# Hybrid decoder step on one core: small transfers issued by SP, gate products as 64 by 64 tiles, pieces of a head in other slots

## The chip, the cores and the metric

One Trainium2 chip, one of its cores. A core has TensorE (PE in the profile), VectorE (DVE), ScalarE (ACT), GpSimd (POOL), SyncE (SP) and 16 DMA engines; each engine works through its own instructions in order and waits for the others on semaphores. The metric is the device time of one execution in microseconds.

## The reference

One step of a decoder layer. 16 meta tokens and 2048 prompt tokens, and 32 sample tokens (8 sequences of 4) with their states, pass through

```python
u = rmsnorm(x, ln_mix) @ w_in                     # six parts of 512 columns
xc = conv4(xa)                                    # causal, 4 taps
r  = sigmoid(blockdiag(w_ra) xc + b_ra)           # 8 heads of 64 channels
ig = sigmoid(blockdiag(w_rx) xc + b_rx)
a  = exp(-8 r softplus(-lam));  h = scan(a h + sqrt(1 - a**2) ig xc)
y_a = h * gelu(ga)                                # RG-LRU group
S  = f S + k v^T;  o = q S                        # HGRN2 group, 4 heads of 128 x 128
y_b = rmsnorm(o) * gn * silu(gb)
x += concat(y_a, y_b) @ w_out
x += relu(rmsnorm(x, ln_mlp) @ w_up)**2 @ w_down
y  = rmsnorm(x, ln_final)
```

in float32. The final states are outputs too.

## The kernel before

Tokens are columns. They go in two passes: `p=0` has 1024 tokens in two tiles of 512, `p=1` has 1072 in three tiles of 358, 358 and 356, the samples among them. Every weight product is three fp32r matmuls (`products`, L481 to L483): high part of weights by high and by low part of the activations, low part of weights by high part. The weights come in 96 blocks of 128 output columns: 20 for the heads (V, G, XA, F, Q of each of four heads), 4 for GA, 8 for the output projection, 64 for the MLP. In the first pass SP loads a block, ACT rounds it (`w_hi`), VectorE (L1438) or POOL (L436) subtracts (`w_lo`), and SP keeps both in DRAM; the second pass loads them back through POOL's queue (L448, L449).

`schedule(p)` (L151) writes the order out by hand. An iteration has the five blocks of head i (the last one the four GA blocks); each block, token tile and half of the contraction is a slot of 12 matmuls: 20 slots per iteration in the first pass (block V is 0 to 3, G 4 to 7, XA 8 to 11, F 12 to 15, Q 16 to 19), 30 in the second. After a slot's matmuls come pieces, mostly of the head before, at slots given by tables, and all engines issue the pieces in the same order. The pieces are: `VT`, `KT` transposes; `D` and `L1` to `L7`, the levels of the decayed attention (D also multiplies q and f on VectorE); `U`, the products that update the state, followed on VectorE by a chain of seven updates `s_in` (L1254); `O`, the head's output, which on TensorE waits for the last of them; `R` and `N`, its norm (N is ACT's `s_in<-aux,o_ss`); `OT`, transposes of that; `Y`, times the output gate on VectorE; `GATE`, the gate products on TensorE (L628) with sigmoid, Exp and Tanh on ACT; `GA` and `GB`, the RG-LRU arithmetic up to the scan, with the square root between them on ACT in GA; `RS`, the norm of the input at the start of a pass; `NF`, `FN`, `FY`, the final norm and the stores of the first pass, which run inside the second; `TURN`, the rounding of the projection's input.

On VectorE a slot begins, at the first slot of a block of the first pass, with the next block's `w_lo`; then the finished unit is read out of its bank (L1340), and after the second XA tile the convolution runs (L1372 to L1380); then the slot's pieces follow. On ACT a slot begins with the rounding of the next block; then the unit's function, then pieces. Main products use four PSUM banks in turn, pieces use another four, numbered by `number_aux`.

The projection starts with `SIDE` units on the first six of eight input blocks (`EARLY`) and finishes them later; `turn` rounds the last blocks' input on ACT and VectorE (L1189). At the end of the second pass the last two output blocks run tile by tile (`FINAL_ORDER`), the sum of squares of a tile comes in the middle of the next unit, and `finish_tile` inverts (L1122) and scales (L1132) a tile before SP stores it.

Of the kernel before, what the change touches and what calls it, by code (L numbers as in the profile page):

```python
# [29 lines left out]
P = 128  # L30
# [5 lines left out]
HEADS = 4  # L36
# [27 lines left out]
SIDE = 4  # L64
# [21 lines left out]
def y_no(p, t, n):  # L86
# [7 lines left out]
               + [(m, t) for t in range(NT[1]) for m in (KB - 2, KB - 1)]]  # L94
# [37 lines left out]
def s_at(p, i, name):  # L132
# [18 lines left out]
def schedule(p):  # L151

    out = []
    for i in range(HEADS + 1):
        blks = [5 * i + b for b in range(5)] if i < HEADS else [GA0 + c for c in range(4)]
        s = 0
        for blk in blks:
            for t in range(NT[p]):
                for half in range(2):
# [5 lines left out]
                    if i >= 1 and s in SLOTS[p]:  # L165
                        pieces.append((SLOTS[p][s], i - 1))
                    if i < HEADS and s == GATE_SLOT[p]:
                        pieces.append(("GATE", i))
# [11 lines left out]
def aux_uses(p, name):  # L180

    if name in ("FN", "FY", "R", "N", "Y", "GA", "GB", "TURN"):
        return 0
    if name in ("RS", "N2", "NF"):
        return NT[p]
    if name == "GATE":
        return 2 * NT[p]
# [22 lines left out]
AUX = number_aux()  # L210


def build(nc, ins, outs):
# [6 lines left out]
    with ExitStack() as ctx:  # L220
# [26 lines left out]
        w_ra = sb("w_ra", [P, 4, P])  # L247
        w_rx = sb("w_rx", [P, 4, P])
# [134 lines left out]

        def rows(c):
# [6 lines left out]
        def _(sync):  # L391
# [10 lines left out]

            load(0, 0)
# [6 lines left out]
            sync.dma_start(w_ra[:, :, :], wra_d).then_inc(const_in, 16)  # L410
            sync.dma_start(w_rx[:, :, :], wrx_d).then_inc(const_in, 16)
# [5 lines left out]
            for j in range(2):  # L417
                sync.wait_ge(w_ready, BLOCKS - 1 + j)
                keep(BLOCKS - 2 + j, j)
            for t, (c0, w) in enumerate(KEPT[1]):  # L420
# [5 lines left out]
        def _(pool):  # L426
# [13 lines left out]
            for j in range(2):  # L440
                split(j, j)
# [22 lines left out]
        def _(pe):  # L464
# [40 lines left out]
            def piece(p, name, i):  # L505
# [10 lines left out]
                elif name == "VT":  # L516
                    if n == 0:
                        pe.wait_ge(const_in, 16 * 3)
# [102 lines left out]
                elif name == "GATE":  # L621
                    if n == 0:
                        pe.wait_ge(const_in, 16 * 3)
# [1027 lines left out]
```

## Time and profile before

| | |
|---|---|
| median of 3 runs | 2451.21 us (2449.23 to 2453.65) |
| profiled execution | 2453.71 us, span 2451.8 us |
| mean granted TensorE clock | 0.988 of full speed |
| busy share of the span | TensorE 97%, VectorE 38%, ACT 26%, POOL 12% |
| DMA | 284.39 MB, mean 116 GB/s |

The span runs from the first to the last instruction. A row of a timeline gives the start and the duration of an instruction, or of a run of equal ones (xN), and in brackets how long its engine stood idle before it and for whom. A row of the waits adds such idle times up. A row of windows gives the busy time of each engine in a stretch, and under PEclk the clock that TensorE was granted, as a share of full speed.

### The profile page before, as it was taken

What the parts mean: (1) busy time and instruction counts of PE and PEld (TensorE: products, weight loads), DVE (VectorE), ACT (ScalarE), POOL (GpSimd) and SP (SyncE); (2) the same over time, 40 slices, a digit from 0 to 9 for tenths busy, and PEclk for the clock granted to TensorE, in tenths of its full rate; (3) what the DMA queues carried; (4) which work ended last, traced back from release to release, by engine and by line L of the source; (5) the groups of instructions that cost most, each with busy time, mean ns of one, the idle gap of its engine ahead of it and who ended that gap; (6) DMA issues with size and microseconds to landing.
All of it is one profiled execution on the core that took longest, in us unless ns stands there. A gap on an engine that the chain in (4) does not pass through costs nothing.

```text
span 2451.8 us, 38616 instructions
## 1 busy us (share of the span) xinstructions
PE 2385.6 (97%) x15850; PEld 2140.7 (87%) x15850; DVE 937.6 (38%) x1593; ACT 645.6 (26%) x1207; POOL 287.1 (12%) x276
## 2 busy tenths in 40 slices
PE   7999998999999999999999999999999999999996
PEld 5777776888888888888898899999999999999996
DVE  6766664421121121223775665544212212211224
ACT  5345343331131121222334234422201201200211
POOL 0000002222122221222000000000001000010000
PEclk9999998999999999999999999999999999999998
DMA  5332324344434444454432222332222322222223
GB/s 200 106 112 100 107 96 175 133 155 147 153 132 153 141 141 154 134 200 156 126 109 70 70 70 87 120 122 86 86 86 89 99 87 86 86 90 98 86 86 106
DMA packets 88178, 284.39 MB, mean 116 GB/s; under 512 B 15872, under 2 KB 19072, under 8 KB 88064
## 3 DMA queue, kind: packets, MB, share of 16 engines
q1 hardware_dynamic: 46512, 158.09, 18.7%
q0 software_dynamic: 27648, 100.68, 12.3%
q10 hardware_dynamic: 13904, 23.95, 2.8%
q8 instruction: 90, 1.47, 0.2%
q14 instruction: 24, 0.20, 0.0%
HBM read 171.06 MB, written 111.62 MB: 115 GB/s over the span
## 4 chain that ended last, share of the span: by engine, by line
PE 87%; DVE 7%; issue 3%; ACT 2%; ACTq 1%; DMA 0%; POOL 0%; DVEq 0%; POOLq 0%
PE bank L481 27%; PE bank L483 27%; PE bank L482 27%; PE aux L628 1%; PE aux L548 1%; DVE a_lo L1197 1%; DVE xc L1380 1%; ACT s_in L737 1%; PE aux L577 1%; PE aux L600 1%; PE aux L599 1%; ACT w_hi L737 0%; DVE xy L1306 0%; DVE rs L1141 0%; DVE xy L1132 0%
## 5 line engine op out<-in xcount | busy, mean ns | idle before, releaser
L481 PE MATMUL bank<-a_hi,w_hi 128*128 128x358 f32 (+3 forms) x2560 | 924.1, 361 | 32.1 <-DVE a_lo L1197 11.3
L482 PE MATMUL bank<-a_lo,w_hi 128*128 128x358 f32 (+3 forms) x2560 | 907.2, 354 | 0.0
L483 PE MATMUL bank<-a_hi,w_lo 128*128 128x358 f32 (+3 forms) x2560 | 907.2, 354 | 0.0
L481 PEld LDWEIGHTS bank<-a_hi,w_hi 128*128 128x128 f32 x2560 | 486.3, 190 | 84.5 <-POOL w_lo L436 19.0
L483 PEld LDWEIGHTS bank<-a_hi,w_lo 128*128 128x128 f32 x2560 | 486.9, 190 | 43.6
L482 PEld LDWEIGHTS bank<-a_lo,w_hi 128*128 128x128 f32 x2560 | 486.8, 190 | 42.7 <-issue 1.5
L481 PE MATMUL bank<-b_hi,w_hi 128*128 128x358 f32 (+3 forms) x1280 | 450.2, 352 | 0.0
L482 PE MATMUL bank<-b_lo,w_hi 128*128 128x358 f32 (+3 forms) x1280 | 449.2, 351 | 0.0
L483 PE MATMUL bank<-b_hi,w_lo 128*128 128x358 f32 (+3 forms) x1280 | 449.0, 351 | 0.0
L1508 DVE TENSOR_TENSOR xy<-xy,bank 128x356 f32 (+6 forms) x160 | 94.0, 588 | 556.1 <-PE bank L483 556.1
L737 ACT ACTIVATE a_hi<-tmp 128x356 f32 (+5 forms) x160 | 88.3, 552 | 817.3 <-DVE tmp L1498 817.3
L436 POOL TENSOR_TENSOR w_lo<-w_st,w_hi 128x1024 fp32r<-128x1024 f32 x74 | 183.8, 2484 | 975.8 <-ACT w_hi L737 975.8
L483 PEld LDWEIGHTS bank<-b_hi,w_lo 128*128 128x128 f32 x1280 | 240.8, 188 | 20.7
L482 PEld LDWEIGHTS bank<-b_lo,w_hi 128*128 128x128 f32 x1280 | 240.3, 188 | 20.7 <-issue 0.2
L481 PEld LDWEIGHTS bank<-b_hi,w_hi 128*128 128x128 f32 x1280 | 240.3, 188 | 19.9 <-issue 0.2
L1498 DVE SCALAR_TENSOR_TENSOR tmp<-bank,rs 128x356 f32<-128x356 f32 (+2 forms) x160 | 94.6, 591 | 332.1 <-PE bank L483 331.2
L448 POOL DMA_DIRECT2D w_hi<-kept_hi x96 | 50.9, 530 | 1139.2 <-PE bank L483 1139.2
L737 ACT ACTIVATE w_hi<-w_st 128x1024 fp32r<-128x1024 f32 x96 | 100.8, 1050 | 276.5 <-PE bank L483 267.9
L1501 DVE TENSOR_TENSOR a_lo<-tmp,a_hi 128x356 f32 (+5 forms) x160 | 95.1, 595 | 197.9 <-ACT tmp L737 197.9
L737 ACT ACTIVATE tmp<-tmp 128x356 f32<-128x356 f32 (+2 forms) x160 | 85.7, 536 | 0.0
L737 ACT ACTIVATE tmp<-xy 128x496 f32<-128x496 f32 (+2 forms) x75 | 40.8, 544 | 147.3 <-DVE xy L1508 147.1
L737 ACT ACT_TABLE_LOAD x57 | 73.1, 1283 | 6.5 <-issue 5.5
(166 smaller groups left out, 1407.5 us busy)
## 6 DMA issues: line engine op xcount, KB each, us to landing
w_st<-in_wall SPq DMA_DIRECT2D x96, 512.0 KB, 4.1
kept_hi<-w_hi SPq DMA_DIRECT2D x96, 512.0 KB, 4.9
kept_lo<-w_lo SPq DMA_DIRECT2D x96, 512.0 KB, 5.7
w_hi<-kept_hi POOLq DMA_DIRECT2D x96, 512.0 KB, 3.8
w_lo<-kept_lo POOLq DMA_DIRECT2D x96, 512.0 KB, 4.6
xs<-in_xT ACTq DMA_DIRECT2D x8, 536.0 KB, 7.7
xy<-in_xT ACTq DMA_DIRECT2D x8, 536.0 KB, 8.3
xy<-in_xT ACTq DMA_DIRECT2D x8, 512.0 KB, 8.2
```

The source lines that it names most:

```text
L436: pool.tensor_tensor(w_lo[:, slot, :], w_st[:, slot, :], w_hi[:, slot, :].bitcast(F32), ALU.subtract).then_inc(w_ready, 1)
L448: pool.dma_start(w_hi[:, slot, :], kept_hi[m]).then_inc(w_again[slot], 16)
L481: pe.matmul(ps, wh, xh, start=(j == 0), stop=False)
L482: pe.matmul(ps, wh, xl, start=False, stop=False)
L483: mm = pe.matmul(ps, wl, xh, start=False, stop=(j == 7))
L548: mm = pe.matmul(ps[s0:s0 + w, HALF * c:HALF * (c + 1)], k[:, at:at + w], right_halves(q, at, w, x), start=True, stop=True)
L577: mm = pe.matmul(ps[:, j * P:(j + 1) * P], k_tok[0:r_, c + j, :], v_tok[0:r_, c + j, :], start=True, stop=True)
L599: pe.matmul(out, q[:, lo_:hi_], s_in[:, c + j, :], start=True, stop=False)
L737: return nc.scalar.activation(out, in_, func, **kw)
L1498: stt(z, bank[lu % 4][:, 0:w], 0.0, rs[:, c0:c0 + w], ALU.max, ALU.mult).then_inc(bank_free[lu % 4], 1)
L1501: tt(a_lo[:, 4 * qd + j, c0:c0 + w], z, a_hi[:, 4 * qd + j, c0:c0 + w].bitcast(F32), ALU.subtract).then_inc(h_ready, 1)
L1508: tt(x, x, bank[lu % 4][:, 0:w], ALU.add).then_inc(bank_free[lu % 4], 1)
```

## The change

Small transfers (masks, sample states, states out, the stores of y of the first pass, the residual reload of the second) move from ACT's queue to SP's. The block-diagonal gate weights become one tensor `w_gate` of four 64 by 64 blocks, and each of a token tile's two products becomes two 64 by 64 products; those of one gate write the two halves of one bank, those of the other gate cross over, so that `ig` is turned back by two half sigmoids. In the second pass the third token tile's gates are a piece of their own, GATE2. Pieces move: in the first pass L1 to N are one slot later, OT and Y are both at 16, GATE at 15; in the second OT and Y at 25, GATE at 23 and 24, GA at 28. The square root becomes a piece GS in slot 0 of the next iteration. RS of the first pass is at 6, the first pass's final norm three slots later. The `w_lo` of blocks 2 to 4 moves from VectorE to POOL. The projection of the first pass has three early units instead of four, and ACT rounds block 25 before it turns the last tile. At the end two units of the last block come before the third tile's. The core of the diff, in the file's order (tables, SP, POOL, TensorE, ACT, VectorE):

```diff
-SIDE = 4
+SIDE = [3, 4]
+DVE_FIRST = 5
-               + [(m, t) for t in range(NT[1]) for m in (KB - 2, KB - 1)]]
+               + [(KB - 2, 0), (KB - 2, 1), (KB - 1, 0), (KB - 1, 1), (KB - 2, 2), (KB - 1, 2)]]
+SUM_AT = {(KB - 1, 1): 0, (KB - 2, 2): 1}
...
-SLOTS = [dict(zip(range(16), PIECES)),
-         dict(zip([0, 4, 5, 6, 8, 9, 10, 12, 13, 14, 15, 16, 18, 19, 21, 22], PIECES))]
-GATE_SLOT = [16, 24]
-GATE_A_SLOT, GATE_B_SLOT = [18, 27], [0, 1]
+AT = [[0, 1] + list(range(3, 15)) + [16, 16],
+      [0, 4, 5, 6, 8, 9, 10, 12, 13, 14, 15, 16, 18, 19, 25, 25]]
+AT_LAST = [AT[0][:-2] + [15, 15], AT[1][:-2] + [22, 23]]
+GATE_SLOTS = [{15: "GATE"}, {23: "GATE", 24: "GATE2"}]
+GATE_TILES = [{"GATE": [0, 1]}, {"GATE": [0, 1], "GATE2": [2]}]
+GATE_A_SLOT, GATE_ROOT_SLOT, GATE_B_SLOT = [18, 28], [0, 0], [0, 1]
...
-RS_SLOT = [7, 1]
-
-FINAL_SLOTS = {6: ("NF", 0), 7: ("FN", 0), 8: ("FN", 1), **{10 + b: ("FY", b) for b in range(8)}}
+RS_SLOT = [6, 1]
+
+FINAL_SLOTS = {9: ("NF", 0), 10: ("FN", 0), 11: ("FN", 1), **{13 + b: ("FY", b) for b in range(8)}}
...
             sync.dma_start(ident[:, :], ident_d).then_inc(const_in, 16)
-            sync.dma_start(w_ra[:, :, :], wra_d).then_inc(const_in, 16)
-            sync.dma_start(w_rx[:, :, :], wrx_d).then_inc(const_in, 16)
+            for h in range(2):
+                r_, o_ = gate_half(h), gate_half(1 - h)
+                sync.dma_start(w_gate[r_, :, r_], wra_d[r_, :, r_]).then_inc(const_in, 16)
+                sync.dma_start(w_gate[r_, :, o_], wrx_d[r_, :, r_]).then_inc(const_in, 16)
+                sync.dma_start(b_rx_turned[o_, :], par_d[r_, PC["b_rx"]:PC["b_rx"] + 4]).then_inc(const_in, 16)
+            load_small(0)
...
+            sync.wait_ge(unit_done, unit_no(0, BLOCKS - KB, 0))
+            load_small(1)
+            sync.wait_ge(x_acc, 2 * KB)
+            sync.wait_ge(x_ready, tile_no(1, NT[1] - 1, KB - 1))
+            load_state(0)
+            for b in range(KB):
+                sync.wait_ge(y_out, b + 1)
+                sync.dma_start(y_d[b, :, META:TH[0]], xy[:, b, META:TH[0]]).then_inc(stored, 16)
+            for i in range(HEADS):
+                for s in (3, 4):
+                    drained(sync, AUX[(1, "U", i)] + s)
+                sync.dma_start(ssn_d[i], tmp[:, :, :]).then_inc(s_store, 16)
...
-            for j in range(2):
-                split(j, j)
+            for n in range(DVE_FIRST):
+                split(n % 2, n)
...
-                    for t, (c0, w) in enumerate(TILES[p]):
-                        for g, wt in enumerate((w_ra, w_rx)):
-                            ps = open_bank(a + 2 * t + g)
-                            pe.matmul(ps[:, 0:w], wt[:, i, :], xc[:, c0:c0 + w], start=True,
-                                      stop=True).then_inc(aux_done, 1)
+                    for t in GATE_TILES[p][name]:
+                        c0, w = TILES[p][t]
+                        for g in range(2):
+                            ps = open_bank(gate_aux(p, i, t) + g)
+                            for h in range(2):
+                                r_, o_ = gate_half(h), gate_half(h ^ g)
+                                mm = pe.matmul(ps[o_, 0:w], w_gate[r_, i, o_], xc[r_, c0:c0 + w], start=True,
+                                               stop=True)
+                            mm.then_inc(aux_done, 1)
...
+                    for t in GATE_TILES[p][name]:
+                        c0, w = TILES[p][t]
+                        u = gate_aux(p, i, t)
+                        filled(act, u)
+                        fn(ta[:, c0:c0 + w], aux[u % 4][:, 0:w], ACT.Sigmoid,
+                           bias=col("b_ra", i)).then_inc(aux_free[u % 4], 1)
+                        u += 1
+                        filled(act, u)
+                        for h in range(2):
+                            r_, o_ = gate_half(h), gate_half(1 - h)
+                            ins = fn(ig[r_, c0:c0 + w], aux[u % 4][o_, 0:w], ACT.Sigmoid, bias=b_rx_turned[o_, i:i + 1])
+                        ins.then_inc(aux_free[u % 4], 1)
+                    if t < NT[p] - 1:
+                        return
...
-                elif name == "GA":
+                elif name == "GS":
                     act.wait_ge(rg_step, rg_at(p, i, "v"))
                     fn(ea[:, 0:TH[p]], ea[:, 0:TH[p]], ACT.Sqrt, scale=-1.0).then_inc(rg_act, 1)
...
-                load_small(p)
-                if p:
-                    load_state(0)
...
-                turn(p, NT[p] - 1, range(EARLY))
                 if p == 0:
                     round_weights(OUT0 + 1)
+                turn(p, NT[p] - 1, range(EARLY))
...
-                    if p == 0 and 0 < blk < OUT0 - 1 and t == 0 and half == 0:
+                    if p == 0 and DVE_FIRST - 1 <= blk < OUT0 - 1 and t == 0 and half == 0:
...
             for m, t in FINAL_ORDER[1]:
                 last_sum(m, t)
-                if t and m == KB - 2:
-                    finish_tile(t - 1, range(3))
-                elif t and m == KB - 1:
-                    finish_tile(t - 1, range(3, KB))
+                if (m, t) == (KB - 1, 1):
+                    finish_tile(0, range(5))
+                elif (m, t) == (KB - 2, 2):
+                    finish_tile(0, range(5, KB))
+            finish_tile(1, range(KB))
             finish_tile(NT[1] - 1, range(KB))
```

## Rows read from the trace of the kernel before

**Rows 1.** waits of TensorE over the whole span: engine, line waited for: us, times, longest us

```profile
PE aux L619 <- ACT s_in L737: 9.3, 13, 2.3
PE bank L481 <- POOL w_lo L436: 7.1, 2, 4.0
PE bank L481 <- DVE v L1340: 6.2, 1, 6.2
PE aux L498 <- ACT rs L737: 5.1, 1, 5.1
...
PE bank L481 <- DMA w_lo<-kept_lo: 3.8, 1, 3.8
...
PE bank L481 <- DVE a_lo L1189: 1.8, 2, 1.1
```

**Rows 2.** busy time by stretch: its length, busy us and instructions per engine, PEclk, DMA share

```profile
386.20:393.00 6.80, 5.83 (x14) 4.80 (x15) 0.00 (x0) 0.00 (x0) 0.92 (x1) 0.50 1.02 390
1314.60:1318.00 3.40, 3.40 (x12) 3.40 (x13) 0.66 (x2) 0.00 (x0) 0.00 (x0) 0.50 0.02 5
1750.00:1800.00 50.00, 50.00 (x308) 50.00 (x307) 9.88 (x19) 4.56 (x11) 4.22 (x8) 1.00 0.25 85
```

**Rows 3.** timeline, start of the first pass: start us, us, engine, line, operation, idle before

```profile
36.77 1.06 ACT L737 ACTIVATE w_hi<-w_st 128x1024 fp32r<-128x1024 f32 x1 [5.33 <-issue]
...
39.10 3.35 DVE L1122 RECIPROCAL rs<-rs 128x512 f32<-128x512 f32 x1
...
43.31 0.76 PE L481 MATMUL bank<-a_hi,w_hi 128*128 128x512 f32 x1 [6.17 <-DVE v L1340]
...
69.98 0.50 PE L481 MATMUL bank<-a_hi,w_hi 128*128 128x512 f32 x1 [1.98 <-DVE w_lo L1438]
```

**Rows 4.** timeline of POOL, projection of the first pass

```profile
381.04 6.08 POOL L436 TENSOR_TENSOR w_lo<-w_st,w_hi 128x1024 fp32r<-128x1024 f32 x1 [12.42 <-ACT w_hi L737]
405.35 2.35 POOL L436 TENSOR_TENSOR w_lo<-w_st,w_hi 128x1024 fp32r<-128x1024 f32 x1 [18.24 <-ACT w_hi L737]
```

**Rows 5.** timelines of TensorE and VectorE, second head iteration, first pass

```profile
125.86 1.95 PE L577 MATMUL aux<-v_tok,k_tok 128*128 128x128 f32 x16
...
130.42 0.38 PE L599 MATMUL aux<-s_in,q 128*128 128x128 f32 x2
...
126.95 3.07 DVE L1254 SCALAR_TENSOR_TENSOR s_in<-s_in,f,aux 128x128 f32<-128x128 f32 x7 [3.32 <-PE aux L577]
...
130.62 0.69 DVE L1340 TENSOR_TENSOR xpad<-bank,rs 128x512 f32<-128x512 f32 x1
...
132.46 3.92 DVE L1380 SCALAR_TENSOR_TENSOR xc<-xpad,par,xc 128x1024 f32<-128x1024 f32 x3
```

**Rows 6.** timelines of ACT and VectorE, gate of the second iteration

```profile
150.90 0.69 ACT L737 ACTIVATE ta<-aux,par 128x512 f32<-128x512 f32 x1 [0.88 <-PE aux L628]
...
156.46 1.14 ACT L737 ACTIVATE ta<-ta,sp 128x1024 f32<-128x1024 f32 x1
...
156.27 0.69 DVE L1340 TENSOR_TENSOR q<-bank,rs 128x512 f32<-128x512 f32 x1 [4.75 <-PE bank L483]
```

**Rows 7.** gate products in the chain that ended last, and one level in TensorE's timeline

```profile
73.01 3.43 PE aux L628 x8
...
1235.86 3.60 PE aux L628 x12
...
118.26 0.69 PE L554 MATMUL aux<-q,k 128*64 128x64 f32 x16
```

**Rows 8.** timeline of ACT, start of the second pass

```profile
1192.20 4.22 ACTq L797 DMA_DIRECT2D s_smp<-in_state  x1
```

**Rows 9.** timeline of TensorE, OT of the first head, second pass

```profile
1312.61 0.66 PE L619 MATMUL aux<-ident,s_in 128*128 128x128 f32 x4 [1.96 <-ACT s_in L737]
```

**Rows 10.** timeline of VectorE, end of the program

```profile
2442.42 2.37 DVE L1122 RECIPROCAL gate<-gate 128x356 f32<-128x356 f32 x1
2444.83 4.09 DVE L1132 SCALAR_TENSOR_TENSOR xy<-xy,par,gate 128x356 f32<-128x356 f32 x8
```

More of the change, by code:

```diff
@@ L164, in schedule @@
                         pieces.append(("RS", 0))
[L165 to L168, printed above, removed]
+                    if i >= 1 and s == GATE_ROOT_SLOT[p]:
+                        pieces.append(("GS", i - 1))
+                    if i >= 1:
+                        at = (AT if i < HEADS else AT_LAST)[p]
+                        pieces += [(name, i - 1) for name, slot in zip(PIECES, at) if slot == s]
+                    if i < HEADS and s in GATE_SLOTS[p]:
+                        pieces.append((GATE_SLOTS[p][s], i))
                     if i < HEADS and s == GATE_A_SLOT[p]:
@@ L180, in aux_uses @@
 def aux_uses(p, name):
[L182 removed]
+    if name in ("FN", "FY", "R", "N", "Y", "GA", "GS", "GB", "TURN"):
         return 0
@@ L185, in aux_uses @@
         return NT[p]
-    if name == "GATE":
-        return 2 * NT[p]
+    if name in ("GATE", "GATE2"):
+        return 2 * len(GATE_TILES[p][name])
     if name == "D" or name[0] == "L":
@@ L210, with gate_aux @@
 AUX = number_aux()
+def gate_aux(p, i, t):
+    name = "GATE" if t < 2 else "GATE2"
+    return AUX[(p, name, i)] + 2 * (t % 2)
 def build(nc, ins, outs):
@@ L401, in load_x0, with load_small, load_state @@
                 sync.dma_start(xs[:, b, c0:c0 + w], xT[b, :, c0:c0 + w]).then_inc((x_in2 if t else x_in)[b], 16)
+            def load_small(p):
+                for b in range(P // BLK):
+                    r_ = slice(BLK * b, BLK * (b + 1))
+                    sync.dma_start(mask[r_, 0:BLK], mask_d[0:BLK, 0:BLK]).then_inc(smp_in, 16)
+                    sync.dma_start(mask[r_, BLK:].rearrange("p (l j) -> p l j", j=HALF),
+                                  mask_d[0:BLK, P:P + 64 * (DIRECT - 1)].rearrange(
+                                      "p (l j) -> p l j", j=64)[:, :, 0:HALF]).then_inc(smp_in, 16)
+                if p == 0:
+                    return
+                for g, (s0, w) in enumerate(blocks(NCH)):
+                    sync.dma_start(smask[s0:s0 + w, :], smask_d[s0:s0 + w, SGRP * g:SGRP * (g + 1)]).then_inc(smp_in, 16)
+                sync.dma_start(h0[:, :, :], h0_d).then_inc(smp_in, 16)
+                sync.dma_start(spad[:, :, :, 0:TAPS - 1], cs_d).then_inc(smp_in, 16)
+            def load_state(i):
+                sync.dma_start(s_smp[:, :, :], ss_d[i]).then_inc(s_load, 16)
             load(0, 0)
@@ L648, in _ @@
                     for name, i in pieces:
-                        if name not in ("FN", "FY", "R", "N", "Y", "GA", "GB", "TURN"):
+                        if name not in ("FN", "FY", "R", "N", "Y", "GA", "GS", "GB", "TURN"):
                             piece(p, name, i)
@@ L657, in _ @@
                 units = [(m, t) for m in range(KB) for t in range(nt)]
-                for m, t in units[:SIDE]:
+                for m, t in units[:SIDE[p]]:
                     if t == 0:
@@ L662, in _ @@
                     out_unit(m, t, range(EARLY))
-                for m, t in units[:SIDE]:
+                for m, t in units[:SIDE[p]]:
                     out_unit(m, t, range(EARLY, KB))
-                for m, t in units[SIDE:]:
+                for m, t in units[SIDE[p]:]:
                     if t == 0:
@@ L920, in piece @@
                     turn(p, i, range(EARLY))
-                elif name == "GATE":
+                elif name in ("GATE", "GATE2"):
+                    if n == 0:
+                        act.wait_ge(const_in, 16 * 7)
                     if i > 0:
@@ L1284, in piece @@
                 elif name == "GA":
-                    a = AUX[(p, "GATE", i)]
                     dve.wait_ge(rg_act, 2 * n + 1)
@@ L1463, in _ @@
                     for name, i in pieces:
-                        if name not in ("RS", "NF", "GATE"):
+                        if name not in ("RS", "NF", "GATE", "GATE2", "GS"):
                             piece(p, name, i)
```

90 lines of the change are left out of this document (33 added, 57 removed).

## The prediction

> **What bounds the kernel now.** I read the busy shares first, then TensorE's waits, then the clock by stretches, then the timeline around each wait. TensorE is busy 97% of the span, so another engine matters only where TensorE stands behind it. The table of waits [rows 1] says where: 9.3 us for ACT's s_in (the normalised head output that OT transposes), 7.1 for POOL's w_lo, 6.2 for the first v, 5.1 for rs at the start of the second pass, 3.8 for a weight reload at the end, 1.8 for the projection's a_lo. [...] In the 3.4 us of the stretch at 1314.6 it issued 12 products instead of 21: 1.5 us lost. After the waits of over 3 us the loss is 2.5 to 3. The change aims at nearly every one of these waits. What has to be asked is what its new slots make late.
>
> The sum is made against the profiled execution, 2453.7 us (2.5 over the median of 2451.2); its differences are applied to the median.
>
> **1. First pass, start: -8.9.** ACT spends 33.0 to 36.7 issuing eight mask transfers (the idle "issue" before w_hi [rows 3]); then come w_hi, the rs square roots, a 3.35 us reciprocal on VectorE, v, and TensorE at 43.31 [rows 3]. With the transfers on SP and RS one slot earlier: TensorE's sums at 33.0, when the squares are ready; ACT's w_hi to 34.1, first root to 34.7, reciprocal to 38.15, v to 38.85, TensorE at 38.95: 4.4 earlier. Its idle time falls from 6.2 to about 1.5, so I also drop the half clock after it (2.5). The wait of 2.0 at 69.98 for VectorE's w_lo [rows 3] goes, as POOL does that subtraction. SP's 12 extra transfers, at .48 each, delay the load of block 2 by some 6 us at most, which is not needed before 33; a POOL split takes 2.35 [rows 4] with 11 us per block, so both are costed at nothing. If VectorE slowed the POOL split of block 2 as at 381.04 (6.08), TensorE would get it 1.3 late.
>
> **2. First pass, U and O one slot later: +22.2.** This is the step that speaks against the change. The recurrence of the state is seven dependent updates on VectorE, 3.07 us, after U's products [rows 5]. Before, they are through when O begins at 130.42, and right there the second XA tile arrives: VectorE reads it out (.69) and convolves it until 136.38 [rows 5]. Now U is at slot 11, and VectorE's order in that slot is read-out, convolution, then U. From the end of slot 11's products: VectorE convolves until +6.0, updates until +9.1, TensorE hears of it at +9.25. TensorE itself needs U's products and one slot, 125.86 to 130.42 = 4.56, and then waits in O for all seven. That is 4.7 us idle, long enough for the half clock, 2.7: 7.4 for each of the three iterations that have both a U and an XA (the fourth U has no convolution, and in the second pass U stays ahead of it). 3 x 7.4 = 22.2. Nothing excludes that the clock stays up: low end 14.1.
>
> **3. First pass, gates ahead of the next rounding: +3.0.** With GATE at slot 15, its six sigmoids, Exp and Tanh stand in ACT's queue before w_hi of the next block at slot 16. The four sigmoids to the end of Tanh took 150.90 to 157.6 [rows 6], 6.7; VectorE's w_lo waits for that w_hi, and Y, Q's read-out and the gate arithmetic queue behind it. So VectorE is about 7 late where it had 4.75 idle before Q [rows 6]: 2.3 to be passed on, and the gate root, now at slot 0 of the next iteration, adds its table load to the chain before D. I take 1.2 of waiting in D and 1.5 more than now in L1 per iteration. Against it, TensorE's own gate products get shorter by 1.7 (part 5), and OT's and KT's small waits (.8) go. Per iteration +1.2 +1.5 -1.7 -.8 = +.2, four times +.8, and in the first iteration block 5's w_lo, 1.45 late, and the OT saving that is not there, .8: +3.0. Bounds: -7 (no wait at all) to +20 (each wait also takes the clock).
>
> **4. Projection of the first pass: -5.4.** POOL's w_lo of the next block took 6.08 instead of 2.35 because VectorE ran its subtractions at the same time [rows 4]; the next came late because ACT rounded it after the tile's own work. These are the waits of 3.1 and 4.0 [rows 1], and both have a half clock behind them [rows 2]. Three early units put ACT's turn before the second; with some 8.1 us needed against 8.2 of cover it is just gone: 4.0 + 2.7 = -6.7. The first stays, as POOL still meets VectorE: 0 to +1.7 because Y comes one slot later; I take +1.3. Bounds -13 and +3.
>
> **5. Gate products, second pass: -5.0.** A gate's six products take 3.60, .60 each [rows 7]; in the first pass four take 3.43. A 64 by 64 tile product streams as many columns, so the price depends on how many run together, and no row shows this form. The nearest row is a level with 128 by 64 tiles: 16 passes in .69 [rows 7], two column halves at once. If all four run at once, a token tile costs .60 (.86 in the first pass) in place of 1.20 (1.72): 3 x .60 + .55 for entering and leaving the mode twice = 2.35, -1.25 a head, four heads -5.0. Bounds: two at once, +.55 a head, +2; one after another, 7.2 + .55, +4.15 a head, +16.6. The extra sigmoid per tile (half the partitions, same columns, .6) is on ACT beside products. The third tile's gates in slot 24 hold up only Exp, wanted four slots later.
>
> **6. Second pass, start: -7.9.** ACT issues 13 transfers, the last alone 4.22 [rows 8]; the sums' banks are held until its roots run, and TensorE waits 5.1 + 1.0 with some 1.8 of half clock after. On SP the same issues follow the first pass's MLP by a wait, ahead of any use. VectorE's wait for masks is then met. The y stores now queue on SP too; the state store behind them has a head's time.
>
> **7. Second pass, OT and Y later: -15.** OT waits for s_in at 1312.61 [rows 9], because the reciprocal of the norm queues behind the convolution. From start to start the three heads lose 2.9, 3.8 and 2.8, and in half clock 1.5, 2.4 and 1.5: 14.9. Three slots of 2 us later s_in is long there. Cover if it is wrong: nothing.
>
> **8. Second projection: -1.2**, the second a_lo wait of [rows 1], behind five stores that ACT issued first.
>
> **9. End: -3.5.** Two more units cover the last reload, so 3.8 of wait and 2.5 of half clock go, and 1.3 at a sum: products end 7.6 earlier. But VectorE now does all of tile 1 after the last sum: it ends its last sum at 2432.3, then a 2.4 reciprocal and eight scales (4.1), then the same for tile 2 [rows 10]: 2445.4 in place of 2448.9, and the store after it as now.
>
> **Sum:** -8.9 +22.2 +3.0 -5.4 -5.0 -7.9 -15 -1.2 -3.5 = -21.7. 2451.2 - 21.7 = 2429.5 us.
>
> **The rivals.**
> *A, the state is not late:* U's update finds VectorE free or O's wait is hidden. For it: only the order in the code shows the collision. Against: the read-out and the update stand in one slot in a fixed order. Without part 2: 2407; with the wait but no half clock, 2421. Chance .22 for the two.
> *B, tiles collide in a bank:* both row halves of one gate write the same PSUM bank. If they can't do so at once, a tile's four products need three steps: second pass 5.4 + .55 a head, +2.35 in place of -1.25, 14.4 over four; first pass 2.6 in place of .86 a tile, of which the waits of part 3 take most, +2.5: 2446. No row shows two row tiles in one bank; chance .12. [...]
> *C, the slower side: the tiles run one after another.* Place: the gate piece of each head. Price +16.6 instead of -5.0, and in the first pass eight products of .86 instead of four, 5.2 a head over the forecast, less 2.7 that the waits of D and L1 take: +10. Total 2429.5 + 21.6 + 10 = 2461. It decides from 21.7 us on, a price of 1.7 per token tile more than forecast. Against it, the rows of the levels, where small tiles do overlap. Chance .08.
> *D, more clock lost:* the waits of D and L1 fall in one stretch of the clock, 2.7 at each of four iterations and again at the later sums: up to +21, 2450. Chance .10.
> *The forecast:* .48.
>
> **How the numbers follow.** About 0.2%, 5 us, is what a measurement of this kernel can tell from no change. The forecast, A and B are faster: .48 + .22 + .12 = .82, and some of D, .84. D's upper end is the same: .07. C and what is left of D, slower: .09. The range leaves out the deepest A and C: 2405 to 2451.
>
> **What would show it.** TensorE in first-pass O waiting for DVE s_in, three times, 4 to 5 us (right) or none (A). Gate products at .60 per token tile (right), 1.8 (B) or 2.4 (C). No OT wait in the second pass, no ACT issue at its start, no wait for block 95. The forecast is wrong if the waits of part 2 are absent, or if D or L1 show over 3 us each.

## The result, and the profile after

The changed kernel takes 2435.11 us (median of 4 runs, 2434.22 to 2435.81) against 2452.43 (2449.23 to 2453.84) for the kernel before on the same chip: ratio 0.9931, 95% interval 0.9914 to 0.9948. That is 17.3 us less; 2429.5 had been forecast, in a range of 2405 to 2451. The profiled execution after is 2434.22 us with a span of 2432.5 and a mean granted clock of 0.991. Its span is 19.2 shorter than that of before (2451.75 to 2432.55), as one profiled execution lies 1.3 over its median and the other 0.9 under it. The stages below are those of the two spans.

Both traces hold the same 11520 main products, so a stage can be measured as the start of the same product in the one and in the other:

| stage (part of the prediction) | forecast | measured |
|---|---|---|
| up to block 4's first product, 69.98 to 63.52, GATE's 1.95 counted later (1) | -8.9 | -8.4 |
| to the projection's first product, 374.80 to 392.71 (2, 3) | +25.2 | +26.3 |
| projection of the first pass (4) | -5.4 | -8.7 |
| MLP of the first pass | 0 | +3.4 |
| start of the second pass (6) | -7.9 | -7.6 |
| heads of the second pass (5, 7) | -20.0 | -17.5 |
| second projection (8) | -1.2 | -1.3 |
| MLP of the second pass, without its end | 0 | -0.4 |
| end (9) | -3.5 | -5.0 |
| sum | -21.7 | -19.2 |

TensorE's waits in the changed kernel (engine, line waited for: us in all, times, the longest), to be held against [rows 1]:

```profile
PE aux L665 <- DVE s_in L1291: 14.3, 4, 4.7
PE bank L547 <- DVE a_lo L1234: 11.0, 1, 11.0
PE aux L614 <- DVE q L1253: 7.7, 4, 2.0
PE aux L601 <- DVE q L1391: 4.7, 4, 1.6
PE bank L547 <- DVE a_lo L1226: 3.1, 1, 3.1
PE aux L564 <- DVE gate L1567: 2.8, 1, 2.8
PE bank L547 <- DVE w_lo L1474: 2.4, 1, 2.4
PE bank L547 <- DVE v L1376: 1.5, 1, 1.5
```

The 11.0 is the wait for the first input at the start of the program, which both kernels have. Of the long waits in [rows 1] none is left in its place; the projection's wait for a_lo has grown from 1.8 to 3.1. TensorE now stands mainly behind VectorE in the first pass: 14.3 us in O for the state, 7.7 in L1, 4.7 in D. The start of the program waits 1.5 for v, where it waited 6.2.

O's wait, on VectorE's and on TensorE's timeline (start, duration, engine, line, operation, idle before), in the second head iteration, to be held against [rows 5]:

```profile
125.19 3.92 DVE L1416 SCALAR_TENSOR_TENSOR xc<-xpad,par,xc 128x1024 f32<-128x1024 f32 x3
...
129.47 3.05 DVE L1291 SCALAR_TENSOR_TENSOR s_in<-s_in,f,aux 128x128 f32<-128x128 f32 x7
```

```profile
132.58 0.79 PE L665 MATMUL aux<-s_in,q 128*128 128x128 f32 x2 [4.70 <-DVE s_in L1291]
133.16 0.63 PE L666 MATMUL aux<-v_tok,attn 128*128 128x128 f32 x2
```

VectorE convolves first (125.19 to 129.11), then updates (129.47 to 132.52), and TensorE is released at 132.58 after 4.70 idle. Its next products start .43 apart, where the same products stood .22 apart before. The window over them, with the granted clock behind the busy times:

```profile
132.50:137.00 4.50, 4.42 (x20) 4.42 (x21) 1.51 (x3) 0.55 (x5) 0.00 (x0) 0.50 0.34 81
```

0.50 again, the level of the first two stretches of [rows 2], right behind the wait.

### The profile page after: what moved, and what is told of

The parts are those of the page before. It is cut to its first block, busy times and chain, and to the rows that moved or that the text cites. A ratio compares the mean times of both kernels' runs of the same rounds, so it can differ in the third digit from the quotient of the medians.

```text
span 2432.5 us, 38811 instructions
## 1 busy us (share of the span) xinstructions
PE 2370.1 (97%) x15930; PEld 2125.6 (87%) x15930; DVE 937.0 (39%) x1590; ACT 657.7 (27%) x1227; POOL 292.1 (12%) x279
## 4 chain that ended last, share of the span: by engine, by line
PE 83%; DVE 2%; ACT 1%; issue 0%; DVEq 0%; ACTq 0%
PE bank L547 27%; PE bank L549 26%; PE bank L548 26%; PE aux L614 1%; DVE xy L1169 1%; PE aux L665 0%; PE aux L666 0%; PE aux L643 0%; PE aux L564 0%; PE aux L697 0%; DVE gate L1159 0%; PE aux L649 0%; PE aux L620 0%; DVE a_lo L1226 0%; ACT L807 0%
```

## The experiments

Every kernel below is the changed kernel with one edit, unless it says otherwise. Where a single time is given, the kernel ran once; the changed kernel's own runs lie between 2434.2 and 2435.8. Stages are compared product by product as above; where an edit left a stage alone, it took the same time within .4 us, but for steps of about 1.5 us at a few places: there the granted clock stood at its lower level, 0.50, for 3.4 us in some runs and not in others, mostly behind a wait of 2 us or less. In the changed kernel's first pass the stretch from slot 4 to slot 12 takes 30.1, 31.7, 30.1 and 31.7 us in the second to the fifth iteration. Where such a step enters a total, it is said.

**1. The state ahead of the convolution.**

```diff
+                    if p == 0:
+                        for name, i in pieces:
+                            if name == "U":
+                                piece(p, name, i)
+                        pieces = [x for x in pieces if x[0] != "U"]
                     if half:
                         queue.append((it, blk, t))
```

on VectorE: U's updates before the read-out of the slot's unit.

> The changed kernel, but in the first pass VectorE does U's updates before it reads out and convolves the second XA tile. Theory (U behind the convolution costs 4.7 us of wait in O and some 2.7 us of half clock in each of three iterations): the three waits of O for s_in go, TensorE is 21 to 23 us earlier at the start of the projection, total 2412 to 2414 us. Rival (the convolution is the load, and the order only shifts it): the convolution ends 4.6 us later, GATE waits for it instead, and less than 8 us are gained, total over 2427.

Measured: 2411.24 us (2410.32 to 2412.07), ratio to the kernel before 0.9834 (0.9817 to 0.985), to be compared with 0.9931; the total is a little under the range. TensorE starts the projection 22.4 us earlier. VectorE's and TensorE's timelines:

```profile
125.89 3.07 DVE L1291 SCALAR_TENSOR_TENSOR s_in<-s_in,f,aux 128x128 f32<-128x128 f32 x7 [5.19 <-PE aux L643]
...
129.33 0.68 DVE L1376 TENSOR_TENSOR xpad<-bank,rs 128x512 f32<-128x512 f32 x1
...
131.17 3.93 DVE L1416 SCALAR_TENSOR_TENSOR xc<-xpad,par,xc 128x1024 f32<-128x1024 f32 x3
```

```profile
129.37 0.38 PE L665 MATMUL aux<-s_in,q 128*128 128x128 f32 x2
```

The updates run right behind U's products, and O starts at 129.37 with no wait. The read-out and the convolution end some 4.3 us later against their slot, and TensorE waited for neither. Of the 22.4, 21.8 lie in O's slot of the three iterations (7.2, 7.6 and 7.0): 4.7 of wait in each, and the rest, 2.6 on average, is what the clock then costs. Part 2 of the prediction stands, and rival A falls.

**2. GATE of the first pass back at slot 16.**

```diff
-GATE_SLOTS = [{15: "GATE"}, {23: "GATE", 24: "GATE2"}]
+GATE_SLOTS = [{16: "GATE"}, {23: "GATE", 24: "GATE2"}]
```

> The changed kernel, with GATE of the first pass back at slot 16, behind the rounding of the next block. Theory (GATE ahead of the rounding makes VectorE late for D and L1 and block 5's weights late): the waits of D (4.7 in all), L1 (7.7) and the w_lo wait of 2.4 shrink to 3 us together, and 8 to 12 us are gained, total 2423 to 2427. Rival (it is the gate root, now in slot 0, that makes D and L1 late): D and L1 wait as long as before and at most 3 us are gained.

Measured: 2423.24 us; 10.7 us earlier at the projection. Waits of TensorE:

```profile
PE aux L665 <- DVE s_in L1291: 14.3, 4, 4.7
...
PE aux L614 <- DVE q L1253: 1.9, 1, 1.9
...
PE aux L601 <- DVE q L1391: 1.3, 1, 1.3
```

O's wait is untouched. L1's falls from 7.7 to 1.9 and D's from 4.7 to 1.3, both now in the first head alone, and the w_lo wait is gone. Against that, GATE itself costs 1.1 us more per iteration at 16. The gate root was still in slot 0, so it wasn't the root but the order of GATE and rounding.

**3. OT and Y of the second pass back at 21 and 22.**

```diff
-      [0, 4, 5, 6, 8, 9, 10, 12, 13, 14, 15, 16, 18, 19, 25, 25]]
+      [0, 4, 5, 6, 8, 9, 10, 12, 13, 14, 15, 16, 18, 19, 21, 22]]
```

> The changed kernel, with OT and Y of the second pass back at slots 21 and 22. Theory (the later OT is worth 15 us): three waits of 2 to 2.4 us in OT for s_in come back with half clock behind each, 13 to 16 us more, total 2448 to 2451. Rival (the transfers that ACT no longer issues had made s_in late): OT waits less than 1 us per head and the total is within 4 us of the changed kernel.

Measured: 2447.73 us, 13.8 more in the heads of the second pass, where 13 to 16 were expected; 1.7 of it lies in the last iteration, which the edit leaves alone (a step of the clock, but for .1), so 12.1. The waits are back:

```profile
PE aux L685 <- ACT s_in L807: 6.5, 6, 1.8
```

**4. Whole gate products.** Block-diagonal weights, two products per token tile and one sigmoid each, in the changed kernel's slots:

```diff
-                        for g in range(2):
+                        for g, wt in enumerate((w_ra, w_rx)):
                             ps = open_bank(gate_aux(p, i, t) + g)
-                            for h in range(2):
-                                r_, o_ = gate_half(h), gate_half(h ^ g)
-                                mm = pe.matmul(ps[o_, 0:w], w_gate[r_, i, o_], xc[r_, c0:c0 + w], start=True,
-                                               stop=True)
-                            mm.then_inc(aux_done, 1)
+                            pe.matmul(ps[:, 0:w], wt[:, i, :], xc[:, c0:c0 + w], start=True,
+                                      stop=True).then_inc(aux_done, 1)
...
-                        for h in range(2):
-                            r_, o_ = gate_half(h), gate_half(1 - h)
-                            ins = fn(ig[r_, c0:c0 + w], aux[u % 4][o_, 0:w], ACT.Sigmoid, bias=b_rx_turned[o_, i:i + 1])
-                        ins.then_inc(aux_free[u % 4], 1)
+                        fn(ig[:, c0:c0 + w], aux[u % 4][:, 0:w], ACT.Sigmoid,
+                           bias=col("b_rx", i)).then_inc(aux_free[u % 4], 1)
```

> The changed kernel with the gate products of the kernel before: block-diagonal weights, two 128 by 128 products per token tile, one sigmoid each; their slots stay as changed. In the changed kernel four tile products start within .02 us and a token tile takes .86 (512 columns) or .61 us. Theory (four at once save half the products' time, and the extra half sigmoid takes some back in the first pass's D and L1 waits): 0.9 us more per head in three heads of the second pass, about nothing in the first head, and in the first pass 1.5 us more of products per head against shorter waits, -2 to +3 in all; total 2436 to 2441. Rival (the extra sigmoid costs more than the products save): total under 2434.

Measured: 2430.62 us, 4.5 less than the changed kernel. The rival holds: by the projection whole products are 8.6 us ahead, and by the end of the second pass's heads they have lost 4.3 of that (1.03 in each of three heads, and 1.6 in the last iteration, nearly all of it a step of the clock; the first head gains .4). Three views show why. The tile products themselves, in the changed kernel's timeline of TensorE (first pass, then both gate pieces of a head of the second):

```profile
61.64 1.95 PE L697 MATMUL aux<-xc,w_gate 64*64 64x512 f32 x16
...
1319.85 1.44 PE L697 MATMUL aux<-xc,w_gate 64*64 64x358 f32 x16
...
1323.38 0.83 PE L697 MATMUL aux<-xc,w_gate 64*64 64x356 f32 x8
```

Two token tiles of 512 columns take 1.95 in place of 3.43 [rows 7]. But ACT, in the changed kernel, and VectorE behind it:

```profile
148.78 0.67 ACT L807 ACTIVATE ta<-aux,par 128x512 f32<-128x512 f32 x1
149.48 1.38 ACT L807 ACTIVATE k_tok<-aux,b_rx_turned 64x512 f32<-64x512 f32 x2
...
156.40 1.04 ACT L807 ACTIVATE w_hi<-w_st 128x1024 fp32r<-128x1024 f32 x1
```

```profile
157.54 1.23 DVE L1474 TENSOR_TENSOR w_lo<-w_st,w_hi 128x1024 fp32r<-128x1024 f32 x1 [8.67 <-ACT w_hi L807]
```

and ACT with whole products:

```profile
147.43 0.67 ACT L802 ACTIVATE ta<-aux,par 128x512 f32<-128x512 f32 x1
...
153.25 1.04 ACT L802 ACTIVATE w_hi<-w_st 128x1024 fp32r<-128x1024 f32 x1
```

From the first sigmoid to the rounding's start it is 7.62 us with tiles and 5.82 with whole products. The two half sigmoids, on 64 partitions each, take 1.38 together (.69 each, where a whole one takes .67 to .69), and the instructions around them start .70 apart, where whole ones start .57 apart. TensorE has meanwhile spent 1.4 us less on the gate's slots, so what is late comes 3.2 us later against TensorE. With whole products D and L1 wait in the first head alone:

```profile
PE aux L612 <- DVE q L1246: 1.9, 1, 1.9
...
PE aux L599 <- DVE q L1384: 1.2, 1, 1.2
```

1.9 and 1.2, much as in run 2.

**5. Masks, sample inputs and the first sample state on ACT again.** The calls of `load_small` and `load_state(0)` move back:

```diff
-            load_small(0)
             with sync.Fori(0, BLOCKS // 2 - 1) as i:
...
-            load_small(1)
...
-            load_state(0)
...
                 act.wait_ge(x_ready, tile_no(p, NT[p] - 1, KB - 1))
+                load_small(p)
+                if p:
+                    load_state(0)
```

> The changed kernel with the masks of both passes, the sample inputs and the first sample state issued by ACT again, where the kernel before had them. Theory (ACT's issues hold up the roots): 3.5 us at the start of the first pass and up to 3 us of half clock behind it, 7 to 8 us at the start of the second pass; total 2446 to 2450. Rival (the start is bound by the squares and the reciprocals): under 4 us in all, total under 2439.

Measured: 2450.06 us, just above the range. The span is 15.8 longer: 5.4 at the first start and 10.6 at the second. The second is more than the 7.6 the change gained there: the clock stays at its lower level for 10.2 us there, against 6.8 in the kernel before. Why the wait itself is longer wasn't followed up. TensorE's waits, and ACT's timeline:

```profile
PE bank L526 <- DVE v L1376: 12.8, 2, 7.8
```

```profile
1210.35 3.73 ACTq L842 DMA_DIRECT2D s_smp<-in_state  x1
1214.18 1.46 ACT L786 ACTIVATE rs<-aux,eps 128x358 f32<-128x358 f32 x3 [11.07 <-issue]
```

One transfer issue of 3.73 stands last in front of the roots, as in [rows 8]. In the changed kernel ACT goes to the roots at once, and SP issues the same transfer beside it in .35:

```profile
1198.97 1.46 ACT L807 ACTIVATE rs<-aux,eps 128x358 f32<-128x358 f32 x3 [1.08 <-issue]
...
1198.97 0.35 SPq L436 DMA_DIRECT2D s_smp<-in_state  x1
```

**6. The old order at the end.** `FINAL_ORDER`, the sums and the finishes of the kernel before.

```diff
-               + [(KB - 2, 0), (KB - 2, 1), (KB - 1, 0), (KB - 1, 1), (KB - 2, 2), (KB - 1, 2)]]
-SUM_AT = {(KB - 1, 1): 0, (KB - 2, 2): 1}
+               + [(m, t) for t in range(NT[1]) for m in (KB - 2, KB - 1)]]
+SUM_AT = {(KB - 2, 1): 0, (KB - 2, 2): 1}
```

> The changed kernel with the last six units, the sums and the tile finishes in the order of the kernel before. Theory (the reload of the last block is uncovered there): TensorE waits 3.8 us for it with 2.5 us of half clock behind, products end 7 to 8.5 us later, of which VectorE's shorter tail gives 2 to 3 back: total 5 to 6 us more, 2440 to 2441. Rival (the end is VectorE's scaling either way): within 1.5 us of the changed kernel.

Measured: 2437.47 us: between the two. Of the span's 3.3 more, 1.4 is a step of the clock in the first head, so the end is 1.8 longer. The wait for the reload is back, but half as long as before:

```profile
PE bank L547 <- DMA w_lo<-kept_lo: 1.9, 1, 1.9
```

The reload's low part landed 4.7 us after its issue here and 6.5 in the kernel before. The products end 5.3 later than in the changed kernel, of which VectorE's shorter tail gives 3.5 back. So 1.8 of the 5.0 gained at the end is the order. Of the other 3.2, 1.9 is the longer wait and 1.0 the longer stretch at the lower clock behind it (6.8 us instead of 3.4), both with a slow transfer in the profiled run of before; .4 lies behind the last product. What made that transfer slow wasn't tried.

**7 and 8. The projection of the first pass.** Block 25 rounded behind the turn of the last tile:

```diff
-                if p == 0:
-                    round_weights(OUT0 + 1)
                 turn(p, NT[p] - 1, range(EARLY))
+                if p == 0:
+                    round_weights(OUT0 + 1)
```

> The changed kernel, with ACT rounding block 25 behind the turn of the last tile again. Theory (the earlier rounding is what took the wait for block 25's low part away, and it costs 1 us in the turn): the a_lo wait falls from 3.1 to about 2 us, and a wait of 1 to 4 us for POOL's w_lo comes in its place, with half clock: total 2435 to 2441. Rival (the rounding never mattered, three early units did it): no w_lo wait, 1 to 4 us less than the changed kernel, total 2431 to 2434.

Measured: 2439.29 us, 2.0 more in this stage (the rest is two steps of the clock, in the first head and in the last iteration of the second pass). Waits of TensorE:

```profile
PE bank L547 <- POOL w_lo L502: 3.1, 1, 3.1
...
PE bank L547 <- DVE a_lo L1226: 1.8, 1, 1.8
```

and four early units:

```diff
-SIDE = [3, 4]
+SIDE = [4, 4]
```

> The changed kernel, with four early units in the projection of the first pass again. Theory (the fourth early unit keeps ACT's turn of the last blocks and so block 26's rounding late): the wait of 4 us for POOL's w_lo before block 26 comes back with 2.7 us of half clock, total 2440 to 2443. Rival (the rounding of block 25 ahead of the turn removed both): within 1 us of the changed kernel.

Measured: 2439.51 us, 5.6 more in this stage, the total a little under the range.

```profile
PE bank L547 <- POOL w_lo L502: 4.0, 1, 4.0
PE bank L547 <- DVE a_lo L1226: 3.1, 1, 3.1
```

Each edit took one of the two waits for POOL's w_lo away, 3.1 and 4.0, and without it that wait is back. They are two causes, and the change needed both.

**9. The old addresses of the MLP's inputs.**

```diff
-        b_rx_turned = sb("b_rx_turned", [P, 4])
+        b_rx_turned = sb("b_rx_turned", [P, 512])
```

> The changed kernel, with the turned bias padded to 512 columns, so that every tensor behind it, the MLP's input halves among them, has the address it had in the kernel before. In the first pass's MLP the changed kernel is .81 us slower in the up-projection of each of four groups (2 ns a product), 3.3 us in all, though nothing there was changed. Theory (the address of the products' input): the up-projections take 43.63 us per four blocks again, 3.3 us are gained, total about 2432. Rival (other traffic or the run): the cadence stays at 229.4 ns and the total within 1 us.

Measured: 2430.86 us. Busy times in 87 us of the same up-projection, but for 3 us at most (behind TensorE's busy time the number of its instructions), in the kernel before, in the changed one, with the padding, and in run 4:

```profile
653.00:740.00 87.00, 87.00 (x385) 71.87 (x384) 21.04 (x32) 24.05 (x38) 19.18 (x8) 1.00 0.43 145
```

```profile
666.00:753.00 87.00, 87.00 (x381) 71.28 (x380) 21.65 (x32) 25.52 (x40) 16.76 (x7) 1.00 0.44 145
```

```profile
653.00:740.00 87.00, 87.00 (x385) 71.96 (x384) 20.24 (x30) 23.30 (x36) 17.52 (x8) 1.00 0.43 145
```

```profile
657.40:744.40 87.00, 87.00 (x381) 71.28 (x380) 21.67 (x32) 25.54 (x40) 16.74 (x7) 1.00 0.43 145
```

385 products, 381, 385, and 381 in run 4. Run 4 has the old gate weights and the small bias besides, so that there the MLP's inputs lie 16 bytes above their old address; its MLP takes as long as the changed kernel's in both passes. With the padding the stage takes what it took before, 3.4 us less than in the changed kernel; in the second pass, whose tiles are 358 wide, the padding costs the 0.4 that the changed kernel had gained there.

**10. All together.** Runs 1, 2 and 9 combined, and in the first projection ACT rounds block 25 and turns the last tile before the last GA unit, VectorE likewise:

```diff
+                    if p == 0 and half and t == nt - 1 and blk == OUT0 - 1:
+                        turn(0, t, range(EARLY))
                     if p == 0:
                         for name, i in pieces:
```

> The changed kernel with U's updates ahead of the second XA tile, GATE of the first pass at slot 16, the padded bias, and in the projection of the first pass the next rounding and the turn of the last tile ahead of the last GA unit's read-out on ACT and VectorE. Theory (the terms add up, and the turn was late for the read-out, its products and Y only): 22.4 + 10.7 + 3.8 from the single runs and 3.1 of wait with 2.6 of half clock at the projection, total 2391 to 2396. Rival (the turn is late for another reason): its wait of 3.1 stays, total 2397 to 2400.

Measured: 2395.83 us (2395.04 to 2396.8), ratio 0.9779 (0.9763 to 0.9795): 39.2 us under the changed kernel in the span, where 22.4 and 10.7 of runs 1 and 2, 3.3 of run 9 and the turn's 3.3 are 39.7. The terms of the single runs add up; the turn's is smaller than the 5.7 that was taken for it, with .8 left of its wait of 3.1 and a new one of .6 for POOL's w_lo.

**11. Two more edits on it:** POOL splits block 5 too (`DVE_FIRST = 6`), and the end is ordered

```diff
-               + [(KB - 2, 0), (KB - 2, 1), (KB - 1, 0), (KB - 1, 1), (KB - 2, 2), (KB - 1, 2)]]
+               + [(KB - 2, 0), (KB - 2, 1), (KB - 1, 0), (KB - 2, 2), (KB - 1, 1), (KB - 1, 2)]]
```

> The best combination so far (U's updates first, GATE at 16, padded bias, early turn), with two more edits: POOL splits block 5 too, and the last six units run so that tile 0's sum comes in the middle of the fourth and tile 1's in the middle of the last unit, VectorE scaling tile 0 one unit earlier and inverting tile 1 before the last sum. Theory: 2 us at the start of the second head, as D and L1 no longer stand behind block 5's split, and 2 to 3 us at the end, where 18 us now pass after the last product: total 2390 to 2393. Rival for the end (the stores are the limit there, .8 us each on SP): the end moves by less than 1 us, total 2393 to 2396.

Measured: 2394.83 us (2394.51 to 2395.58), ratio 0.9772 (0.9755 to 0.9788): no clear difference from run 10, and the theory of neither edit is borne out. Up to the projection the profiled execution is 1.3 us faster, but D and L1 wait as long as in run 10's, 1.3 and 1.9; run 10's stands for 3.4 us at the lower clock behind them (at 91 us), and this one doesn't. So a gain by the first edit is not shown. With the second the end takes .8 longer. TensorE's waits from 2360 us to the end:

```profile
PE aux L564 <- DVE gate L1577: 4.8, 2, 2.5
```

One of the two is new, 2.3 us in the middle of the last unit: tile 1's sum is asked for while VectorE still scales tile 0. The program ends 2.45 us behind VectorE's last scaling, as in run 10, so the stores weren't the limit either; the order moved the wait.

**12. Run 10 with whole gate products.**

> The first combination (U's updates first, GATE of the first pass at 16, MLP inputs at their old addresses, early turn), but with whole gate products and one sigmoid each as in the kernel before. In the changed kernel whole products were 4.3 us faster in all: 8.6 gained in the first pass, 4.3 lost in the second. Theory (the half sigmoids cost time only where GATE stands ahead of the next rounding, so that ACT's gate sets D and L1): with GATE at 16 the tile products pay in both passes, and whole ones cost 4.3 us in the second and 4 to 6.5 in the first: total 2404 to 2407. Rival (the half sigmoids cost the first pass wherever GATE stands): the first pass is as fast or faster, total under 2400.

Measured: 2395.26 us (2395.08 to 2396.67), ratio 0.9774 (0.9757 to 0.979): no difference from run 10. The theory falls here, and the rival holds. By the projection whole products are 2.5 us ahead: they cost 1.4 more in the first gate, but then the first head's D and L1 wait .2 in place of 3.2, and 1.1 is run 10's step of the clock behind these waits. In the second pass's heads they lose the lead again. In a later head of the first pass the tile products gain only .23, as GATE at 16 now stands behind OT and Y in one slot and needs the banks that Y reads; TensorE's timeline in run 10:

```profile
141.69 1.09 PE L697 MATMUL aux<-xc,w_gate 64*64 64x512 f32 x8
143.02 1.73 PE L697 MATMUL aux<-xc,w_gate 64*64 64x512 f32 x8 [0.24 <-DVE xy L1321]
```

From the first tile product to the next main product it is 2.99, against 3.04 for whole products in run 12: the second token tile starts late, and its two gates then run one after the other, two products at once (starts at 143.02, 143.50, 143.68 and 144.16). What is saved in products is lost in that.

## Why the prediction was right

The mechanisms of most parts held, and the likeliest case was the one that came, with something of rival D. That the sum came within 2.5 us of the measured one is in part luck: two misses of over 3 us, part 4's and the MLP's, cancel.

The half clock in the prediction's sums is the 0.50 of [rows 2], where a product took .28 us (12 in 3.4) and one at 1.00 took .162. Part 2, the step against the change, came out as worked: 4.70 of wait where 4.7 was taken, 2.6 of clock on average where 2.7, 21.8 in the three slots where 22.2; run 1 removes it and leaves the other stages as they were. Parts 1, 6 and 8 are within .5 us. Run 5 shows ACT's issues behind part 6 and behind 5.4 of part 1's 8.4; the rest of part 1, and part 8, weren't tried by themselves. Of the 17.5 that parts 5 and 7 gained, run 4 gives 2.7 to the gates, which leaves 14.8 for OT, where 14.9 was taken; run 3, undoing OT alone, cost 12.1, as its waits are .7 shorter than in the kernel before and its three heads stand 10.2 us at the lower clock instead of 13.6.

Part 3 came near in its sum (about 3.9 measured where 3.0 was taken; D and L1 wait 1.2 and 1.9 per iteration, about as forecast), but partly by luck. Of the 3.9, 3.1 are two steps of the clock behind L1's waits, which the sum had left to rival D; and the gate products save 1.4 a head, not 1.7, as the price of going into and out of the tiles, which part 5 counts, was left out in part 3. Part 5's words that the extra sigmoid is "on ACT beside products" do not hold in the first pass, nor in the first head of the second. In the first pass the half sigmoids were what made D and L1 late, together with GATE's place: with whole products the first pass is 8.6 us faster (run 4), with GATE behind the rounding 10.7 (run 2), and either one alone ends D's and L1's waits in all heads but the first.

Part 5's step that failed is the price around the tiles, not in them: four products did run at once, a round every .31 us, two rounds a token tile as taken. The .55 for going into and out of the tiles was my estimate, which no row shows. A head's gates cost 3.60 - 1.03 = 2.57 where 2.35 was taken; six rounds are 1.86 of it, so going in and out cost about .7; and the first head loses .4, its third tile waiting for ACT's sigmoids to free a bank: -2.7 in place of -5.0. Rival D came in part: two steps of 1.5 us behind L1's waits are in the changed kernel's trace. Rivals B and C fall by the row of the tile products: 16 passes in 1.95, where the eight of the whole products took 3.43 [rows 7], so that each round of four took .43, the time of one; and in run 10, at 143.02, the two products of one gate, alone in their bank, start within .01 us of each other. The two row tiles of a gate wrote the two halves of one bank side by side, at .43 a round of 512 columns, so in time the measurement does not bear B out.

Part 4 went wrong at "The first stays, as POOL still meets VectorE". They did meet, but the other engine paid for it. In the kernel before VectorE's subtractions began first, ahead of POOL's split (its subtraction that makes `w_lo`) of 6.08 at 381.04 [rows 4]:

```profile
378.85 6.07 DVE L1189 TENSOR_TENSOR a_lo<-xy,a_hi 128x512 fp32r<-128x512 f32 x10
```

In the changed kernel POOL began first:

```profile
397.01 2.36 POOL L502 TENSOR_TENSOR w_lo<-w_st,w_hi 128x1024 fp32r<-128x1024 f32 x1 [16.98 <-ACT w_hi L807]
```

```profile
397.95 1.98 DVE L1226 TENSOR_TENSOR a_lo<-xy,a_hi 128x512 fp32r<-128x512 f32 x1
```

```profile
400.07 0.76 PE L547 MATMUL bank<-a_hi,w_hi 128*128 128x512 f32 x1 [3.11 <-DVE a_lo L1226]
```

Before, the split ended 2.2 us behind VectorE's ten subtractions, about what it takes alone; run 7 has the same again (VectorE from 399.41 to 405.48, POOL from 401.60 to 407.68). After, the split took its 2.36, and VectorE's first subtraction took 1.98, where the nine behind it take .66 to .68 each. So both of POOL's waits went, as runs 7 and 8 show, instead of one. In their place came one for a_lo, 3.11 where I had taken .7 + 1.3. The 1.3 us that VectorE's subtraction lost is the difference: in run 7, where ACT rounds late and VectorE begins first, this wait is 1.8. -8.7 in place of -5.4.

Part 9 was 1.5 too small: the products ended 8.1 earlier where 7.6 was taken, and what follows the last product grew by 3.1 where 4.1 was taken. But it was built on a wait of 3.8 for the reload, and run 6, with the same order, has 1.9: only 1.8 of the 5.0 is the order, and the rest is that execution's slow transfer. VectorE's tail is as described, one whole tile and then the next, and 3.1 of the 8.1 that the products gained go into it:

```profile
2417.15 2.38 DVE L1159 RECIPROCAL gate<-gate 128x358 f32<-128x358 f32 x1
2419.57 4.10 DVE L1169 SCALAR_TENSOR_TENSOR xy<-xy,par,gate 128x358 f32<-128x358 f32 x8
2423.59 2.37 DVE L1159 RECIPROCAL gate<-gate 128x356 f32<-128x356 f32 x1
2426.00 4.09 DVE L1169 SCALAR_TENSOR_TENSOR xy<-xy,par,gate 128x356 f32<-128x356 f32 x8
```

Against all this stands the MLP of the first pass, +3.4, for which the prediction had no step: the diff doesn't touch its code, but the new tensors move the addresses of its inputs (run 9).

## What to carry to other kernels

Where a piece is moved to a later slot, read for each engine what stands ahead of it in the new slot, and for whom it was just in time in the old one: U was ready as O began, and one slot cost more than any gain of this change. A long wait was paid about one and a half times here (4.7 us cost 7.3 on average, 4.0 in run 8 cost 5.6), as TensorE went on at a granted clock of 0.50. Where VectorE and POOL subtract at the same time, ask which one begins first: here the other one paid, POOL with 6.08 for a split in place of 2.36, or VectorE with 1.98 for a subtraction in place of .66 to .68. And a sigmoid split in two halves by partitions cost ACT .69 for each half, as much as the whole one, so it belongs where ACT has slack.

## What the runs showed of the hardware that was not expected

The pace of a product changed here with the address of its input. With b_hi and b_lo 2032 bytes lower (2048 saved on weights, 16 added), the 384 products of 512 columns in an up-projection's eight blocks went from 87.3 to 88.1 us, 2 ns each in 227, and those of the down-projections, whose input hadn't changed its address, stayed where they were; padded back, the 384 took 87.3 again. Products of 358 columns went the other way, by 0.4 us in the whole pass. It is not the distance: in run 4 both tensors lie 16 bytes above their old address, and the times are those of the changed kernel, 88.1 again. 2032 bytes down and 16 up differ by 2048 bytes. Other offsets were not tried.

The lower clock, 0.50, was not certain behind a short wait. In the eight kernels that have L1's wait of 2 us in every iteration, the stretch from slot 4 to slot 12 took 30.0 to 30.1 or 31.3 to 31.7 us behind that same wait; behind the waits of 4.7, three in each of nine kernels, the lower clock came each time. Nor did it need a wait: in the last iteration of the second pass TensorE went on at the lower clock in runs 3, 4 and 7, and in the changed kernel at the same place it did not, though in none of the four it waited for another engine there. Run 7, right before and after the step (under PEclk 1.00, then 0.50):

```profile
1541.60:1545.00 3.40, 3.37 (x17) 1.66 (x15) 2.65 (x9) 0.42 (x1) 0.00 (x0) 1.00 0.01 2
```

```profile
1545.20:1548.60 3.40, 3.40 (x13) 3.40 (x13) 3.15 (x6) 0.00 (x0) 0.00 (x0) 0.50 0.00 0
```

In the first stretch TensorE was busy with the state's products, U, and with four products on 32 rows. What brings the lower clock in one run and not in another stays open.
